# Decode attention in a two-layer decoder: where its query tiles are spread, when the second cache load goes out, and how its partial results are combined

## The chip, the cores and the metric

The kernel runs on one core of one Trainium2 chip. The metric is the device time in microseconds (us) of one execution of the whole program. All data is float32.

## The reference

Two decoder layers are run for a prompt of 1024 tokens and for 8 sequences of 4 new tokens each (the sample group), which share all weights. The 32 new tokens and the prompt run through the same linear layers. A layer adds to x, in order, a token mixer, a cross attention and a mixture of experts. The token mixer has three parts (a pooling mixer, latent attention, gated linear attention "GLA"). What the change touches is the latent attention of the sample group:

```python
ckv_past = cache_ckv[l][page_table].reshape(DB, past_len, KV_LORA)   # 8 x 4096 x 128
kpe_past = cache_kpe[l][page_table].reshape(DB, past_len, ROPE_DIM)  # 8 x 4096 x 32
...
s = (jnp.einsum('bthc,blc->bhtl', ql, kc) + jnp.einsum('bthr,blr->bhtl', qp, kr)) * MLA_SCALE
s = jnp.where(k_pos <= pq, s, -jnp.inf)
p = jax.nn.softmax(s, axis=-1)
o_lat = jnp.einsum('bhtl,blc->bthc', p, kc)
yb = jnp.einsum('bthc,chv->bthv', o_lat, lw['w_uv'])
```

The keys are 4096 cached positions, gathered by page, and the 4 new ones; a sequence has 8 heads x 4 tokens = 32 query rows. The result goes, with the two other parts of the mixer, into the output projection.

## The kernel before

The engines' programs are written out by hand, one for each engine, in the order in which the engine runs them; semaphores tie them together. A layer (variable `l`) falls into numbered stages. At the end of stages 2, 3, 4, 5 and 9 `stage_end` makes TensorE, VectorE, ScalarE and GpSimd each drain and wait for all four; SyncE, which issues the plain DMAs, waits only where its program says so. `step.mark` counts an instruction, `step.sync` waits for all that were counted, calling `step(...)` does both. Most tiles are views (`view(at, ...)`) at hand-chosen addresses of one array, `arena`, so tiles of different stages share bytes. A TensorE product in float32 shows as two records in the trace, a transposition as one.

**Stage 3** is the GLA. GpSimd forms its operands, VectorE its scans. TensorE keeps its clock up in pauses with `keep_clock(bank, n)`: n products of the identity with ones into a bank that is free (L774). Beside it, stage 4 is prepared. The queries of the sample group, `q_dec` (128 latent columns on partitions, 8 sequences, 32 rows), must be there once more in a form in which 32 partitions of a key block meet 32 partitions of the query: for a key step b = 1 to 4 the tile pair `q8[b][x]`, x = 0 or 1, holds partitions 32(b-1) to 32b of `q_dec` four times, copy a in half a % 2 at partitions 32a; the rest is zero. `q8[0]` is the same for the rotary part. The pairs for b = 1 and 2 are written in stage 3 by SyncE's DMAs (`spread_q`, L606), those for b = 3 and 4 at the end of stage 3 by GpSimd (`spread_q`, L2824): it clears them, copies, and counts `g_zero` to 2. Around that GpSimd issues the gathers (indirect DMAs) of cache load 0 and, after the copies, of cache load 1 (`cache_load`, L2817: 2 MB of latent keys and 0.5 MB of rotary keys of one sequence). At the end SyncE stores the GLA states (L625); `states_stored` counts their landings.

**Stage 4** loops over the 8 sequences n. GpSimd issues cache load n (n >= 2) when the keys of n - 2 have begun to be turned, and from n = 4 on when the values of n - 4 are done, as there are four key buffers `ck`. VectorE turns the keys in five steps b (`turn_keys`, L2350) into three buffers `ct`. TensorE makes the scores of each step with `q8[b]` (`scores`, L1178); for n = 0 step 1 waits for the DMA'd spreads and step 3 for `g_zero` = 2. After n = 0 it makes the scores of the new tokens (`new_scores`, L1162), and VectorE, before it turns the keys of n = 1, their maxima (`new_maxima`, L2340). VectorE takes the maxima over the keys, ScalarE the exponentials; TensorE turns these and multiplies them with the keys: partial results `o_part[n]`, unnormalised, for 4 key groups x 32 rows on partitions.

The **tail** of stage 4 (TensorE from L1231) combines them. Maxima and sums go through TensorE's transposition and VectorE, and come back as weights: `w_sel` for the four key groups, `pn_w` for the new tokens. Then the products `w_sel` x `o_part` and `pn_w` x `ckv_tok` sum into rows of queries, which VectorE copies to `o_row`; two transpositions and a copy make `o_lat` (latent on partitions), and the eight products with `wuv` and a copy by ScalarE end the stage. Between these, `project` does pieces of the output projection of the next stage; they need nothing of the tail and fill TensorE's waits.

## Time and profile before

| | |
|---|---|
| median of 3 runs | 2510.03 us (2509.2 to 2511.72) |
| profiled execution | 2510.03 us, span of its instructions 2508.2 us |
| mean granted TensorE clock | 0.972 of full speed |
| busy share of the span | TensorE 92%, VectorE 47%, ScalarE 26%, GpSimd 19% |
| stage 4 in the profile | 516.3 to 607.4 us (layer 0), 1772.5 to 1863.7 us (layer 1) |

The profile is of one execution. PE is TensorE's products, PEld its weight loads, DVE is VectorE, ACT ScalarE, POOL GpSimd, SP SyncE; a name with q is the engine's sequencer, which also issues DMAs. In a timeline a row merges like instructions that follow each other; x is their number, and the bracket at the end is the idle time before them with what ended it. Ends of products are modelled, and a product's record is longer than its turn on the pipelined engine.

### The profile page before, as it was taken

How to read it: one execution, taken by the hardware profiler on the slowest of the kernel's cores; microseconds unless marked ns; L12 is line 12 of the kernel's file. 1: busy time of each engine (PE TensorE's matmuls, PEld its weight loads, DVE VectorE, ACT ScalarE, POOL GpSimd, SP SyncE). 2: the span in 40 equal slices, each digit the busy share in tenths (PEclk: the TensorE clock that was granted, in tenths of full speed). 3: DMA queues.
4: the chain of work that ended last, by engine and by line, in shares of the span. 5: the costliest groups of instructions: out<-in, count | busy, mean ns of one | idle time of the engine just before them, and what ended most of it. 6: DMA issues, size and time to landing. Idle time of an engine off the chain costs nothing.

```text
span 2508.2 us, 41476 instructions
## 1 busy us (share of the span) xinstructions
PE 2316.8 (92%) x17596; PEld 1367.6 (55%) x17596; DVE 1167.1 (47%) x2072; ACT 654.2 (26%) x1404; POOL 480.7 (19%) x590
## 2 busy tenths in 40 slices
PE   8999998889999999999899999988899999999985
PEld 5644556756666674333366445567566675733332
DVE  2364555974232354333253555559741432633334
ACT  1033444422102230111220334544220032211113
POOL 6003422520100001111260033225200000011113
PEclk9999999989999999999999999999899999999997
DMA  5001001163142148999830010011531421689996
GB/s 194 11 20 29 13 12 43 44 234 135 42 162 85 68 178 316 404 423 422 325 121 11 20 31 11 12 43 44 215 119 42 154 77 67 248 350 413 422 417 256
DMA packets 80289, 390.82 MB, mean 156 GB/s; under 512 B 20943, under 2 KB 25165, under 8 KB 60589
## 3 DMA queue, kind: packets, MB, share of 16 engines
q1 hardware_dynamic: 61948, 309.38, 32.2%
q0 software_dynamic: 17568, 76.57, 8.0%
q8 instruction: 143, 2.34, 0.4%
q10 hardware_dynamic: 576, 2.10, 0.2%
q14 instruction: 54, 0.43, 0.1%
HBM read 355.31 MB, written 41.41 MB: 158 GB/s over the span
## 4 chain that ended last, share of the span: by engine, by line
PE 74%; DVE 12%; issue 5%; ACT 3%; PEld 3%; DMA 1%; POOL 1%; POOLq 1%; PEldq 1%; SPq 0%; ACTq 0%; DVEq 0%
PE ps L1484 12%; PE ps L801 9%; PE ps L824 8%; PE ps L1508 6%; PE ps L1392 5%; PE ps L892 5%; PE ps L972 4%; PE ps L1192 4%; PE ps L984 3%; PE ps L1000 2%; PEld ps L824 2%; DVE arena L2225 2%; PE ps L950 2%; PE ps L1470 2%; PE ps L1214 1%
## 5 line engine op out<-in xcount | busy, mean ns | idle before, releaser
L1484 PE MATMUL ps<-arena 128*32 128x512 f32 x2304 | 319.4, 606 | 22.9 <-issue 17.1
L824 PE MATMUL ps<-arena,ring 128*128 128x352 f32 x936 | 279.6, 462 | 1.0 <-ACTq L489 1.0
L801 PE MATMUL ps<-x,ring 128*128 128x352 f32 x768 | 231.2, 463 | 10.8 <-DMA x<-in_x 9.3
L824 PEld LDWEIGHTS ps<-arena,ring 128*128 128x128 f32 x936 | 178.9, 191 | 99.8 <-issue 1.2
L2654 DVE COPY arena<-ps 128x1024 f32<-128x1024 f32 x44 | 53.9, 1224 | 340.4 <-PE ps L1470 340.4
L801 PEld LDWEIGHTS ps<-x,ring 128*128 128x128 f32 x768 | 146.8, 192 | 92.4 <-issue 12.7
L1484 PEld LDWEIGHTS ps<-arena 128*32 128x32 f32 x2304 | 93.0, 112 | 189.4 <-issue 189.4
L1508 PE MATMUL ps<-arena 128*32 128x512 f32 x1408 | 160.2, 595 | 3.9 <-ACT arena L1901 3.9
L2874 POOL DMA_INDIRECT arena<-xrow,arena x46 | 46.8, 1017 | 590.3 <-DVE arena L2629 318.5
L972 PE MATMUL ps<-arena 96*128 96x512 f32 (+3 forms) x384 | 145.2, 487 | 0.0
L1392 PE MATMUL ps<-arena,ring 128*128 128x352 f32 x384 | 117.7, 463 | 1.6 <-DVE arena L2487 1.6
L1670 ACT ACTIVATE ring<-ps 128x512 f32<-128x512 f32 (+2 forms) x192 | 87.1, 490 | 121.6 <-PE ps L984 121.6
L892 PE MATMUL ps<-arena,x 128*128 128x512 f32 x256 | 115.9, 614 | 2.2 <-ACT arena L1618 2.2
L1484 PE MATMUL ps<-ring,arena 128*32 128x512 f32 x512 | 116.8, 610 | 0.0
L1192 PE MATMUL ps<-arena 64*32 64x256 f32 x2560 | 89.9, 414 | 22.0 <-DVE arena L2359 12.8
L984 PE MATMUL ps<-consts,ring 128*128 128x128 f32 x576 | 89.1, 282 | 22.2 <-ACT ring L1675 9.1
L1675 ACT ACTIVATE ring<-ps,nmax 128x128 f32<-128x128 f32 (+7 forms) x128 | 94.5, 740 | 52.9 <-DVE nmax L2128 52.4
L2359 DVE STREAM_TRANSPOSE arena<-arena 128x1024 f32<-128x1024 f32 x80 | 95.4, 1224 | 24.9 <-PE ps L1192 22.4
L2126 DVE TENSOR_TENSOR ps<-ps,consts 128x128 f32<-128x128 f32 x128 | 38.3, 299 | 146.3 <-PE ps L972 145.4
L1896 ACT ACTIVATE arena<-ps 128x256 f32<-128x256 f32 x44 | 16.9, 383 | 333.1 <-PE ps L1484 333.1
L2127 DVE TENSOR_REDUCE nmax<-ps 128x1 f32<-128x128 f32 (+7 forms) x128 | 97.0, 758 | 4.4
L1392 PEld LDWEIGHTS ps<-arena,ring 128*128 128x128 f32 x384 | 71.8, 190 | 46.0 <-issue 6.8
(470 smaller groups left out, 3675.1 us busy)
## 6 DMA issues: line engine op xcount, KB each, us to landing
arena<-in_w_gu SPq DMA_DIRECT2D x52, 2048.0 KB, 13.9
arena<-in_w_dn SPq DMA_DIRECT2D x64, 1024.0 KB, 12.1
ring<-in_ring SPq DMA_DIRECT2D x56, 512.0 KB, 3.7
ring<-in_w_gu SPq DMA_DIRECT2D x12, 2048.0 KB, 13.2
arena<-yrow SPq DMA_DIRECT2D x16, 1024.0 KB, 9.4
arena<-in_mem_k SPq DMA_DIRECT2D x16, 512.0 KB, 7.2
arena<-in_mem_v SPq DMA_DIRECT2D x16, 512.0 KB, 9.2
xrow<-arena SPq DMA_DIRECT2D x16, 512.0 KB, 8.3
```

Source lines behind the costliest of these rows:

```text
L801: mm = pe.matmul(ps[:, PIECE_BANKS[n % len(PIECE_BANKS)], 0:CH], ring[:, j % RING, k, :], x[:, k, tok], start=k == 0, stop=k == KT - 1)
L824: mm = pe.matmul(ps[:, (j % 2) * NCH + c, 0:CH], ring[:, j // per, (j % per) * units + k, :], src[:, k, tok], start=k == k0, stop=k == uni ...
L892: mm = pe.matmul(ps[:, 6 + t % 2, :], x[:, k, t * P:t * P + m], wvg[:, k, :], start=k == 0, stop=k == KT - 1)
L972: mm = pe.matmul(ps[:, bank + at // 512, 0:end - at], q_h[0:QK, b, qb * P:(qb + 1) * P], k_h[0:QK, b, at:end], start=True, stop=True)
L984: mm = pe.transpose(ps[:, bank, (kb % 4) * P:(kb % 4 + 1) * P], prob[:, e, kb * P:(kb + 1) * P], ident)
L1192: mm = pe.matmul(ps[ND * g:ND * (g + 1), 4 + 2 * (n % 2) + h, 256 * x:256 * (x + 1)], q8[b][x][r, n, :], ct[r, m % NCT, 8 * g:8 * (g + 1), ...
L1392: mm = pe.matmul(ps[:, (j % 2) * NCH + c, 0:CH], ring[:, slot, (j % 2) * XH + k, :], co[:, k, tok], start=k == 0, stop=k == XH - 1)
L1484: mm = pe.matmul(ps[r, 2 + n % 2, :], xb_t[:, n % 2, k, r], w_gu[e % NW][:, k, :], start=k == 0, stop=k == KT - 1, skip_group_check=True)
L1508: mm = pe.matmul(ps[r, 4 + f, :], h_t[:, k, r], w_dn[e % NW][:, k, f * 512:(f + 1) * 512], start=k == 0, stop=k == 1, skip_group_check=True)
L1675: act.activation(prob[:, e, 0:w], ps[:, 2 * e:2 * e + 2, :].rearrange("p a n -> p (a n)")[:, 0:w], ACT.Exp, bias=nmax[:, e, 1:2], scale=ML ...
L2127: step(dve.reduce_max(nmax[:, e, 0:1], sc, AX))
L2359: dve.transpose(ct[:, m % NCT], keys).then_inc(ct_ready, 1)
```

## The change

- Each pair `q8[b]` becomes one tile in which the halves x are interleaved per sequence (`[DB, 2, ND]`), so a spread writes runs of 32 columns, 32 columns apart.
- GpSimd's `spread_q` goes. The tiles for b = 3 and 4 lie elsewhere; GpSimd clears them in stage 4, after it has issued cache load 1, and SyncE spreads them by eight DMAs once `g_zero` is 2. TensorE's step 3 of n = 0 waits for these DMAs.
- Cache load 1 moves from the end of stage 3 to stage 4, behind the wait for `states_stored`. Key buffers and several small tiles move to other addresses.
- In the tail, the transposed result is made at once, with `o_part[n]` and `ckv_tok` as the weights and `w_sel` and `pn_t` as the moving operand. `pn_t` is the transposed `pn_w`, by two transpositions and a copy; `o_row`, its copy and two transpositions go. `project(1, 0)` is no longer cut in two but stands whole behind the combination, and `keep_clock` comes in at two places.

The diff, without some renamed addresses and the matching line of `q_pe`:

```diff
+        q8 = [view(at, DB, 2, ND) for at in (SC + 2560, SC + 1536, SC + 2048, SC + 4096, SC + 4608)]
...
-        ck = [view(at, BLK, P) for at in (XN, XN + 13312, XN + 5120, XN + 9216)]
+        ck = [view(at, BLK, P) for at in (XN, XN + 5120, XN + 9216, XN + 13312)]
...
@@ SyncE @@
                     for a in range(4):
-                        sp.dma_start(q8[b][a % 2][KROW * a:KROW * (a + 1)], q_dec[KROW * (b - 1):KROW * b]).then_inc(kr_or_q_moved, 16)
+                        sp.dma_start(q8[b][KROW * a:KROW * (a + 1), :, a % 2, :], q_dec[KROW * (b - 1):KROW * b]).then_inc(kr_or_q_moved, 16)
...
                     sp.dma_start(outs["gla_s"][bass.ds(l, 1), :, h].rearrange("a b k v -> (a k) b v"), d_state[rows, :, cols]).then_inc(states_stored, 16)
+                sp.wait_ge(g_zero, 2)
+                for b in (3, 4):
+                    spread_q(b)
@@ TensorE @@
-                    if n == 0 and b == 1:
-                        pe.wait_ge(kr_or_q_moved, 48 + 16 * 8)
-                    if n == 0 and b == 3:
-                        pe.wait_ge(g_zero, 2)
+                    if n == 0 and b >= 1:
+                        pe.wait_ge(kr_or_q_moved, 48 + 16 * (8 if b <= 2 else 16))
...
                 project(0, 0)
+                keep_clock(2, 6)
                 pe.wait_ge(pd_ready, DB + 1)
...
-                project(1, 0, (PART_K,))
+                keep_clock(4, 4)
                 pe.wait_ge(tail_dve, 7)
+                for g in range(2):
+                    mm = pe.transpose(ps[:, 6, 64 + g * ND:64 + (g + 1) * ND], pn_w[0:ND, 4 * g:4 * g + 4, :].rearrange("p b k -> p (b k)"),
+                                      ident[0:ND, 0:ND])
+                mm.then_inc(tail_pe, 1)
+                pe.wait_ge(tail_dve, 8)
                 pe.wait_ge(o_kept, DB)
                 for n in range(DB):
-                    pe.matmul(ps[ND * (n % 4):ND * (n % 4 + 1), (4, 7)[n // 4], 0:P], w_sel[:, n, :], o_part[n],
-                              start=True, stop=False, skip_group_check=True)
-                pe.wait_ge(tail_dve, 8)
-                for n in range(DB):
-                    mm = pe.matmul(ps[ND * (n % 4):ND * (n % 4 + 1), (4, 7)[n // 4], 0:P], pn_w[:, n, :], ckv_tok[0:ND, :],
-                                   start=False, stop=True, skip_group_check=True)
+                    r = slice(ND * (n % 4), ND * (n % 4) + ND)
+                    out = ps[:, 4 + n % 4, (n // 4) * ND:(n // 4 + 1) * ND]
+                    pe.matmul(out, o_part[n], w_sel[:, n, :], start=True, stop=False)
+                    mm = pe.matmul(out, ckv_tok[r, :], pn_t[r, n // 4, :], start=False, stop=True)
                 mm.then_inc(tail_pe, 1)
-                project(1, 0, range(PART_K + 1, KT))
-                pe.wait_ge(tail_dve, 9)
-                for g in range(2):
-                    mm = pe.transpose(ps[:, 4, 256 + g * P:256 + (g + 1) * P], o_row[:, g, :], ident)
-                mm.then_inc(tail_pe, 1)
+                project(1, 0)
@@ VectorE @@
-                dve.tensor_copy(o_row, ps[:, 4:8:3, 0:P]).then_inc(tail_dve, 1)
+                step.sync()
+                dve.tensor_copy(pn_t, ps[:, 6, 64:64 + 2 * ND].rearrange("p (g q) -> p g q", g=2)).then_inc(tail_dve, 1)
                 dve.wait_ge(tail_pe, 6)
-                dve.tensor_copy(o_lat, ps[:, 4, 256:512].rearrange("p (b h t) -> p h b t", b=DB, h=H)).then_inc(tail_dve, 1)
+                dve.tensor_copy(o_lat[:, :, 0:4, :], ps[:, 4:8, 0:ND].rearrange("p b (h t) -> p h b t", h=H)).then_inc(tail_dve, 1)
+                dve.tensor_copy(o_lat[:, :, 4:8, :], ps[:, 4:8, ND:2 * ND].rearrange("p b (h t) -> p h b t", h=H)).then_inc(tail_dve, 1)
@@ GpSimd @@
                 cache_load(0)
-                pool.wait_ge(g_dve, 1)
-                step.mark(pool.memset(view(Q8[3], 2 * DB, ND), 0.0))
-                step.mark(pool.memset(q8[4][0], 0.0))
-                step(pool.memset(q8[4][1], 0.0))
-                pool.wait_ge(ck_full[0], 32)
-                step.mark(spread_q(3))
-                spread_q(4).then_inc(g_zero, 1)
-                pool.wait_ge(g_zero, 2)
-                cache_load(1)
...
-                for n in range(2, DB):
-                    if n == 2:
+                for n in range(1, DB):
+                    if n == 1:
                         pool.wait_ge(states_stored, 16 * (DB + 4 + 2 * GH))
...
                     cache_load(n)
+                    if n == 1:
+                        step.mark(pool.memset(q8[3], 0.0))
+                        step.sync()
+                        pool.memset(q8[4], 0.0).then_inc(g_zero, 1)
```

## Rows read from the trace of the kernel before

**Rows 1.** The page's chain that ended last, shares by engine.

```profile
...
PE 74%; DVE 12%; issue 5%; ACT 3%; PEld 3%; DMA 1%; POOL 1%; POOLq 1%; PEldq 1%; SPq 0%; ACTq 0%; DVEq 0%
...
```

**Rows 2.** Timeline at the seam of stages 3 and 4: start, length, engine, operation.

```profile
...
515.03 1.85 SPq L625 DMA_DIRECT2D out_gla_s<-arena  x4
...
516.28 0.23 DVE L2339 COPY arena<-arena 128x128 f32<-128x128 f32 x1 [1.28 <-POOLq L489]
516.42 4.69 DVE L2359 STREAM_TRANSPOSE arena<-arena 128x1024 f32<-128x1024 f32 x4
...
519.07 0.94 POOL L2820 DMA_INDIRECT arena<-in_cache_ckv,page_i  x1 [10.39 <-DVE arena L2359]
520.31 0.94 POOL L2820 DMA_INDIRECT arena<-in_cache_kpe,page_i  x1 [0.30 <-issue]
...
```

**Rows 3.** Timeline of TensorE at the start of stage 4.

```profile
...
517.81 6.61 PE L1192 MATMUL ps<-arena 64*32 64x256 f32 x160 [3.61 <-DVE arena L2359]
...
527.25 0.24 PE L1169 MATMUL ps<-arena 32*32 32x32 f32 x2
530.24 6.35 PE L1192 MATMUL ps<-arena 64*32 64x256 f32 x128 [2.75 <-DVE arena L2359]
...
```

**Rows 4.** Windows around two restarts: window, length, busy times, granted clock, DMA.

```profile
...
516.00:522.00 6.00, 4.19 (x80) 2.54 (x88) 5.26 (x6) 0.00 (x0) 1.87 (x2) 0.50 0.48 90
522.00:524.00 2.00, 2.00 (x80) 1.47 (x72) 0.82 (x1) 0.00 (x0) 0.00 (x0) 0.98 0.94 385
608.00:610.00 2.00, 2.00 (x5) 1.10 (x4) 0.00 (x0) 0.00 (x0) 0.00 (x0) 0.50 0.58 109
...
```

**Rows 5.** Timeline of GpSimd in stage 3, a clear of 512 columns.

```profile
...
500.30 0.52 POOL L2835 MEMSET arena<- 128x512 f32 x1 [11.23 <-DVE arena L2308]
...
```

**Rows 6.** Timeline of SyncE at the start of stage 3.

```profile
...
420.78 5.14 SPq L609 DMA_DIRECT2D arena<-arena  x8
...
```

**Rows 7.** DMA from 519 to 530, one cache load: busy tenths in 40 slices, queue.

```profile
...
DMA  2000009570196696969999695918999811100000
...
q0 software_dynamic: 288, 2.62, 64.2%
...
```

**Rows 8.** DMA in the expert stage from 1013 to 1021: packets by queue.

```profile
...
q1 hardware_dynamic: 241, 2.57, 78.1%
q0 software_dynamic: 240, 0.70, 21.8%
...
```

**Rows 9.** DMA from 514 to 519, the state stores (queue q1).

```profile
...
DMA  5899989953211006984598559855886100000000
...
q1 hardware_dynamic: 1088, 0.26, 29.4%
...
```

**Rows 10.** Timeline of the tail of stage 4, TensorE and VectorE.

```profile
...
595.36 1.45 PE L1176 MATMUL ps<-arena,ring 128*128 128x352 f32 x4
596.64 0.27 PE L1236 MATMUL ps<-consts,arena 128*8 128x128 f32 x1
...
602.73 0.86 PE L1176 MATMUL ps<-arena,ring 128*128 128x352 f32 x2
...
604.10 0.64 PE L1255 MATMUL ps<-arena,rope 32*32 32x128 f32 x16
...
606.26 0.66 PE L1265 MATMUL ps<-arena 128*64 128x32 f32 x16 [0.52 <-DVE arena L2398]
607.40 3.30 PE L824 MATMUL ps<-arena,ring 128*128 128x352 f32 x5 [0.49 <-ACTq L489]
...
603.18 0.40 DVE L2393 TENSOR_TENSOR rope<-rope,ps 32x256 f32<-32x256 f32 x1
...
```

**Rows 11.** Timeline of TensorE in stage 3, clock-keeping products.

```profile
...
493.65 3.74 PE L777 MATMUL ps<-consts 128*128 128x128 f32 x32
...
```

**Rows 12.** Timeline of TensorE, the two last transpositions of stage 3.

```profile
...
513.89 0.31 PE L1157 MATMUL ps<-consts,arena 32*128 32x32 f32 x2 [0.24 <-DVE arena L2243]
...
```

**Rows 13.** Waits from 500 to 620: who for whom, us in total, times, longest.

```profile
...
PE ps L1192 <- issue: 5.5, 3, 2.1
...
```

44 lines of the change are left out of this document (18 added, 26 removed).

## The prediction

> **What bounds the kernel now.** I read the page first: the chain of work that ended last is 74% TensorE and 12% VectorE [rows 1]. So the question for every edit is whether TensorE's stream, or the hand-over it waits for, moves. The diff touches decode attention (stage 4 of each of the two layers), its ends and the end of stage 3. I then read the timeline of these stretches in layer 0; layer 1 repeats them, so each price counts twice.
>
> At the seam VectorE starts stage 4 at 516.28, 1.28 us after its last work, released by GpSimd's drain [rows 2]. SyncE had issued the four state stores from 515.03, and GpSimd issued the next pair of cache loads at 519.07 and 520.31 [rows 2]. The profile credits that wait to VectorE's keys, but of its four transpositions from 516.42 to 521.1 [rows 2] the first, which alone is waited for, ends by 517.7; what came last is the landing of the stores, 2.6 us after the last was issued (near 516.4). TensorE runs the five score steps of batch 0 from 517.81 without a break, then the scores of the new tokens until 527.49, then waits 2.75 us for VectorE and goes on at 530.24 [rows 3]. The clock is at 0.50 of full speed (1.2 of 2.4 GHz) while it restarts and full from 522 [rows 4]. A score step is 32 records. Four of them took 6.35 us mostly at the low clock [rows 3], 1.6 us each; so step 3 starts near 517.8 + 3 x 1.6 = 522.6.
>
> **The change at the front of stage 4.** Queries for steps 3 and 4 are now spread by eight DMAs of SyncE. Their order is: state stores land, GpSimd issues cache load 1, clears two buffers, releases SyncE; SyncE issues; they land; TensorE's step 3 starts. In the kernel before, all of it lay in stage 3.
>
> The start: 519.07, the same as now, since the stores are issued by an order that doesn't depend on the barrier. The issues of load 1 end at 521.25 [rows 2]. Two clears of 512 columns at 0.52 [rows 5] and their hand-overs: 522.5. SyncE's eight spreads of today took 5.14 us to issue, 0.64 each [rows 6]: 522.6 to 527.7. The first arrives at the engines about 1.2 us after its issue, near 523.8.
>
> What they meet there: GpSimd, free at 522.5, at once issues load 2 behind load 1 (its wait, one step of keys, is fulfilled). One load is 288 packets and takes 64.2% of 11 us, 7.1 us of every DMA engine; its packets set in 1.5 us after the issue, at 520.5 [rows 7]. Two back to back end near 534.6. The new layout of the query buffers (two head groups interleaved) cuts each spread's rows into pieces of 32 columns, 128 bytes: 32 x 8 = 256 packets for a spread, 16 per engine and one that signals, 136 for all eight.
>
> Who goes first? In the expert stage, where a GpSimd queue of 4 KB rows and SyncE's weight queue compete, 8 us hold 240 packets of the one and 241 of the other [rows 8]: one by one, whatever their size. Then the spreads get one small packet per large one while loads last. Of the 36 large packets per engine (2 x 288 / 16) about 5 have gone by 523.8 and 31 are left, so 105 small ones wait until 534.6 (and 0.6 us for the 31). Their price: the state stores' 1088 packets of 256 bytes take 29.4% of 5 us times 16 engines, 21.6 ns each [rows 9]; 105 x 21.6 = 2.3 us, perhaps half for 128 bytes. The stores' packets stop at 518.0 [rows 9] and GpSimd goes on at 519.07, 1 us for the signal. I take all landed at T = 537.5, between 534.6 + 0.6 + 1.2 + 1 and 534.6 + 0.6 + 2.3 + 1. Bounds: 529.7, if the spreads are served as they come (last issue at 527.1, 2.6 us to land as the stores); 540, if a small packet costs twice the row.
>
> The Trainium skill ("DMA: Bandwidth & Descriptors", Queues, rings and completion order) says that an engine round-robins between rings a packet at a time, typically 9 to 17 descriptors. By that rule the 17 of one spread would pass in one turn and T be the lower bound; it is the first rival below. The count of rows 8 agrees with taking turns but shows one descriptor per turn.
>
> From T on: TensorE has stood since 522.6; its stop at 514.2 [rows 12] was enough for 0.50 from 516 on [rows 4]. So steps 3 and 4 run at 1.6 each and part of the new scores is slow: 3.2 + 3.1 (from 524.42, where the scores end, to 527.49 [rows 3]) + 0.4 = 6.7. They end at 544.2 instead of 527.5: **16.7 us** per layer (8.9 at the lower bound, 19.2 at the upper). Behind them in VectorE's order stand the maxima of the new tokens and then all keys of batch 1, so nothing overtakes; load 3 is issued after the first of these and shifts with them. Loads 1 and 2 are late by 12 and 3 us against today but land before batches 1 and 2 ask for them, under this same wait. That cover costs them nothing.
>
> The barrier: GpSimd no longer drains a load in stage 3, so stage 4 can start up to 1.1 us earlier [rows 2]. It buys nothing: steps 0 to 2 end earlier and wait for the same T. Without the wait it would be worth 1.1. GpSimd's eight copies in stage 3 disappear; GpSimd had idled there. The early spreads of batches 1 and 2 get small packets too, but are needed 90 us later; the addresses moved and the copies that fill the first buffer keep their shapes. All nothing.
>
> **The change in the tail.** Six clock-keeping products (12 records) go in front of the transposes of the maxima. Today these follow projection 0 without a pause, 596.64 after 595.36 + 1.45 [rows 10]. Such products run 32 in 3.74 us, 0.112 each [rows 11]: 1.3 us, all on TensorE's path, since probabilities, last values and the result follow in its order; VectorE's softmax sums have slack. Below nothing isn't possible: the clock is full there, none is to be won.
>
> Then from the transposed weights at 602.73: eight records of clock keeping, 0.9, to 603.6, level with VectorE's two products (603.58 [rows 10]). New: two transposes of 32 rows, 0.31 [rows 12], and a small copy, with hand-overs 0.35: 604.3. The combination makes the transposed result at once, 16 products of 32 columns, 32 records; but each loads 128 columns of weights, which four groups of 32 did side by side before. Bounds: 0.09 each, as the new scores' 33 records in 3.1 us [rows 3], and 0.112 [rows 11]: 2.9 to 3.6, I take 3.2, to 607.5; today the two blocks end at 604.74 [rows 10]. VectorE's two half copies (the whole 256 columns cost 0.4 at such a row [rows 10]) hide under projection 1, now whole and in front of the output product: 1.45, to 609.0. From output product to the next stage stay 1.14 [rows 10]: 610.1 against 607.40, 2.7. The removed round trip, two transposes and a copy, is in this difference. With 1.3: **4.0 us** per layer, 3.3 to 5.
>
> In layer 0 the next stage now starts at 0.50 clock [rows 4], about 1.7 us lost in its first four. The new tail has TensorE busier just before the seam; I count these **1.7** as gained once, bounds 0 and 1.7.
>
> Sum: 2 x 16.7 + 2 x 4.0 - 1.7 = 39.7 us. The profiled execution took 2510.03 us with a span of 2508.2, and is itself the median of the runs. Forecast 2550, its own range 2542 to 2559 (T at 534 to 540, the tail's bounds).
>
> **Rivals.**
> 1. The small packets get through as they come: an engine passes all 17 of a spread in one turn. T = 529.7, delay 8.9. For it: no row shows 128-byte packets beside a load. Against: rows 8. 2 x 8.9 + 8.0 - 1.7 = 24.1: 2534. (This is the rule of the Trainium skill's page "DMA: Bandwidth & Descriptors" named above.)
> 2. The spreads cost more than T says: a small packet is dear, or loads 1 and 2 are slowed by two thousand of them and program fetches wait too. T past 540: 2 x 20 + 10 = 50 or more, 2560 and up.
> 3. The other side: the stage absorbs the delay, because not TensorE but something behind it sets its pace. The place: TensorE's idle time between batches, 3.61 + 2.75 [rows 3] and 5.5 us of "issue" in three gaps [rows 13], 11.9 per layer. If the front delay fell wholly into it, it would cost nothing, and any more would be gain. It decides only if T is the early one and nearly all goes: 2 x (8.9 + 4.0 - 11.9) - 1.7 = +0.3, 2510. Against: the chain runs through TensorE, and the two waits stand in series with the new one.
>
> **How the numbers follow.** Forecast 0.60; rival 1 0.27; rival 2 0.09; rival 3 0.04. The range 2531 to 2560 leaves out rival 2, rival 3 and a little of rival 1's lower side. The bound of what this kernel can tell from no change is 0.2%, 5 us. Rival 3 splits into faster 0.02 and same 0.02; all else is slower, 0.96.
>
> **What would show it.** In the profile after: a stop of TensorE inside batch 0's scores of about 15 us (7 for rival 1), released by a DMA into the arena; both clears after 521; SyncE's eight issues between 522 and 528; small packets in number only after 534; the clock at 0.50 after the stop; 12 records of clock keeping ahead of the transposes; the combination at 2.9 to 3.6 us. Wrong would be: step 3 starting before 529, later idle gaps that have gone, or cache loads that come late for batches 1 and 2.

## The result and the profile after

| | before | changed kernel |
|---|---|---|
| median | 2510.88 us (4 runs, 2509.20 to 2513.45) | 2572.86 us (4 runs, 2569.37 to 2576.91) |
| ratio | | 1.0247, 95% interval 1.0227 to 1.0266 |
| profiled execution | 2510.03, span 2508.2, clock 0.972 | 2552.38, span 2550.6, clock 0.965 |

The change costs 62 us, where 40 were forecast; the range ended at 2560. The one profiled execution of the changed kernel is some 20 us shorter than its four timed ones, which all had a mean clock of 0.960. So it must be read place by place, and its own total explains only part. Medians and ratios are of executions in the usual state; two of 24 executions of the kernel before on the third chip, 2702 and 3445 us at clocks of 0.867 and 0.646, are left out.

The chain has kept its bound and gained waits for a DMA, 3% against 1% (it answers to [rows 1]).

```profile
PE 73%; DVE 11%; issue 4%; ACT 3%; DMA 3%; PEld 2%; POOL 1%; SPq 1%; POOLq 1%; PEldq 0%; DVEq 0%; ACTq 0%
```

**The front** (answers to [rows 2, 3, 5, 6]): timeline of the changed kernel at the seam, layer 0.

```profile
514.64 0.31 PE L1158 MATMUL ps<-consts,arena 32*128 32x32 f32 x2 [0.24 <-DVE arena L2242]
...
517.42 5.38 PE L1191 MATMUL ps<-arena 64*32 64x256 f32 x96 [2.48 <-DVE arena L2358]
519.84 0.94 POOL L2822 DMA_INDIRECT arena<-in_cache_ckv,page_i  x1 [29.86 <-DMA out_gla_s<-arena]
...
522.02 0.54 POOL L2841 MEMSET arena<- 128x512 f32 x1
522.62 0.52 POOL L2843 MEMSET arena<- 128x512 f32 x1
523.17 10.71 SPq L607 DMA_DIRECT2D arena<-arena  x8
523.30 0.94 POOL L2822 DMA_INDIRECT arena<-in_cache_ckv,page_i  x1 [0.15 <-issue]
...
538.33 3.67 PE L1191 MATMUL ps<-arena 64*32 64x256 f32 x64 [15.53 <-DMA arena<-arena]
...
548.21 1.11 PE L1191 MATMUL ps<-arena 64*32 64x256 f32 x16 [2.75 <-DVE arena L2358]
```

TensorE has three score steps (96 records), stands 15.53 us for a DMA into the arena, makes steps 3 and 4, and batch 1 starts at 548.21. From the last transposition of stage 3 that is 33.57 us, against 16.35 before (513.89 to 530.24, [rows 3, 12]): 17.2 more. Layer 1 has 17.1 more. SyncE's eight issues take 10.71 us instead of 5.14: the first six follow each other at 0.6 to 0.7, the seventh comes 4.3 and the eighth another 2.4 later.

Packets by queue (q0 GpSimd's loads, q1 SyncE's spreads), from 527.5 to 535 and from 535 to 539; before 527 there is none of q1:

```profile
q0 software_dynamic: 392, 3.01, 97.1%
q1 hardware_dynamic: 405, 0.05, 4.4%
...
q1 hardware_dynamic: 1762, 0.21, 53.9%
q0 software_dynamic: 29, 0.07, 4.7%
```

As long as the loads run, small packets pass one for one with those of the loads, 414 of the 2176 until 535; 1762, 110 an engine, go through as the loads end and behind them.

**The tail** (answers to [rows 10]): timeline of TensorE, layer 0.

```profile
613.34 1.45 PE L1177 MATMUL ps<-arena,ring 128*128 128x352 f32 x4
614.63 1.50 PE L778 MATMUL ps<-consts 128*128 128x128 f32 x12
...
622.06 1.16 PE L778 MATMUL ps<-consts 128*128 128x128 f32 x8
...
623.77 0.41 PE L1258 MATMUL ps<-arena 128*128 128x32 f32 x2 [0.32 <-DVE arena L2396]
624.11 0.40 PE L1259 MATMUL ps<-arena 32*128 32x32 f32 x2
...
626.24 0.64 PE L1258 MATMUL ps<-arena 128*128 128x32 f32 x2
...
631.87 2.71 PE L1177 MATMUL ps<-arena,ring 128*128 128x352 f32 x4
...
636.04 4.41 PE L825 MATMUL ps<-arena,ring 128*128 128x352 f32 x14 [0.49 <-ACTq L487]
```

One row is one product (two records). L1258 is a product with `o_part`, L1259 one with `ckv_tok`; they alternate 16 times from 623.77 to 631.87, 8.1 us, 6.2 in layer 1. A product takes 0.335 us at first and 0.565 from 625.1 on, and `project(1, 0)` behind them 2.71 instead of 1.45. The granted clock shows why (windows of the changed kernel; the clock is the third figure from the end; answers to [rows 4]):

```profile
530.00:538.00 8.00, 0.00 (x0) 0.00 (x0) 0.00 (x0) 0.00 (x0) 0.00 (x0) 0.50 0.90 278
621.00:625.00 4.00, 3.69 (x56) 3.10 (x48) 0.96 (x3) 0.28 (x1) 0.00 (x0) 1.00 0.00 0
628.00:632.00 4.00, 4.00 (x16) 3.55 (x15) 0.02 (x1) 0.00 (x0) 0.00 (x0) 0.50 0.00 0
```

The whole tail, from `project(0, 0)` to the first product of stage 5, takes 22.70 us in layer 0 and 20.84 in layer 1, against 12.04 and 12.05: 10.7 and 8.8 more, where 4.0 were forecast.

The places where the two profiles drift apart, given as the start of the same work after minus before: last transposition of stage 3 +0.8, `project(0, 0)` of layer 0 +18.0, end of the tail +28.6, end of the experts of layer 0 +25.1, last transposition of stage 3 in layer 1 +18.0, end of its tail +40.9, end of the program +42.4. Between the stages that the diff touches, some 10 us are given back in this one execution; where is said under after_again.

### The profile page after: what moved, and what is told of

Read it like the earlier page. It is cut to its first block, busy times and chain, and to the rows that moved or that the text cites. A ratio compares the mean times of both kernels' runs of the same rounds, so it can differ in the third digit from the quotient of the medians.

```text
span 2550.6 us, 41562 instructions
## 1 busy us (share of the span) xinstructions
PE 2336.2 (92%) x17636; PEld 1385.2 (54%) x17636; DVE 1166.7 (46%) x2074; ACT 653.9 (26%) x1404; POOL 472.5 (19%) x574
## 4 chain that ended last, share of the span: by engine, by line
PE 73%; DVE 11%; issue 4%; ACT 3%; DMA 3%; PEld 2%; POOL 1%; SPq 1%; POOLq 1%; PEldq 0%; DVEq 0%; ACTq 0%
PE ps L1483 12%; PE ps L802 8%; PE ps L825 8%; PE ps L1507 6%; PE ps L1391 5%; PE ps L893 4%; PE ps L973 4%; PE ps L1191 3%; PE ps L985 2%; DVE arena L2224 2%; PE ps L1001 2%; PEld ps L825 2%; PE ps L951 2%; PE ps L1469 2%; DMA arena<-yrow 1%
## 5 line engine op out<-in xcount | busy, mean ns | idle before, releaser
L1483 PE MATMUL ps<-arena 128*32 128x512 f32 x2304 | 317.0, 602 | 21.9 <-issue 16.2
L2655 DVE COPY arena<-ps 128x1024 f32<-128x1024 f32 x44 | 53.9, 1225 | 336.3 <-PE ps L1469 336.3
L1674 ACT ACTIVATE ring<-ps,nmax 128x128 f32<-128x128 f32 (+7 forms) x128 | 94.5, 740 | 52.9 <-DVE nmax L2127 52.4
L2358 DVE STREAM_TRANSPOSE arena<-arena 128x1024 f32<-128x1024 f32 x80 | 95.9, 1227 | 21.5 <-PE ps L1191 17.3
```

Source lines behind the costliest of these rows:

```text
L1483: mm = pe.matmul(ps[r, 2 + n % 2, :], xb_t[:, n % 2, k, r], w_gu[e % NW][:, k, :], start=k == 0, stop=k == KT - 1, skip_group_check=True)
L1674: act.activation(prob[:, e, 0:w], ps[:, 2 * e:2 * e + 2, :].rearrange("p a n -> p (a n)")[:, 0:w], ACT.Exp, bias=nmax[:, e, 1:2], scale=ML ...
L2358: dve.transpose(ct[:, m % NCT], keys).then_inc(ct_ready, 1)
```

## The experiments

Differences are of medians, against the kernel before on the same chip (2505.3 us for the first eight, on two chips, 2507.3 for the last four). The ratio was not formed from the medians and can differ from them: front_only's 1.0133 is 33 us, where its medians are 38.8 apart. In the profiles three lengths were taken: **T**, from the last transposition of stage 3 to step 3; **B**, from the same transposition to batch 1; **tail**, as above. T and B count from the second transposition of its row, 0.1 us after the start of the row, from which 33.57 and 16.35 above are counted. Each has a value for layer 0 and one for layer 1. front_wide, front_hold2 and front_hold_both are made from front_only and have the tail of the kernel before; tail_no_keep, tail_grouped, tail_wide and tail_halves are made from tail_only.

| kernel | median us | difference | ratio, 95% interval | T | B | tail |
|---|---|---|---|---|---|---|
| before | 2505.3, 2507.3 | | | 8.5, 8.6 | 16.3, 16.4 | 12.1, 12.1 |
| changed (profile) | | | | 23.6, 23.5 | 33.5, 33.4 | 22.7, 20.8 |
| after_again | 2562.83 | +57.5 | 1.0209 (1.0168 to 1.0250) | 23.5, 23.8 | 34.2, 33.7 | 20.9, 21.8 |
| front_only | 2544.08 | +38.8 | 1.0133 (1.0094 to 1.0172) | 23.5, 23.6 | 32.9, 34.3 | 12.1, 12.1 |
| tail_only | 2528.03 | +22.7 | 1.0078 (1.0054 to 1.0102) | 10.2, 8.6 | 17.9, 16.3 | 22.1, 21.2 |
| tail_no_keep | 2524.21 | +18.9 | 1.0072 (1.0051 to 1.0094) | 8.6, 8.8 | 16.4, 16.6 | 19.5, 20.8 |
| tail_grouped | 2516.17 | +10.8 | 1.0051 (1.0034 to 1.0067) | 8.5, 8.6 | 16.3, 16.3 | 17.6, 15.4 |
| tail_wide | 2512.11 | +6.8 | 1.0018 (0.9997 to 1.0039) | 8.7, 8.5 | 16.4, 16.2 | 15.5, 15.5 |
| front_wide | 2534.59 | +29.3 | 1.0116 (1.0096 to 1.0136) | 22.1, 24.0 | 32.0, 33.8 | 12.1, 12.1 |
| front_hold2 | 2525.04 | +19.7 | 1.0078 (1.0057 to 1.0099) | 17.1, 17.5 | 26.9, 27.2 | 12.1, 12.1 |
| tail_halves | 2509.40 | +2.1 | 1.0016 (0.9999 to 1.0033) | 8.5, 8.5 | 16.3, 16.2 | 15.8, 15.8 |
| before_load1 | 2504.31 | -3.0 | 0.9991 (0.9976 to 1.0006) | 7.8, 7.1 | 16.6, 16.4 | 12.1, 12.1 |
| front_hold_both | 2523.63 | +16.3 | 1.0062 (1.0041 to 1.0083) | 12.2, 12.3 | 24.0, 24.0 | 12.1, 12.1 |
| after_mended | 2533.73 | +26.4 | 1.0105 (1.0082 to 1.0128) | 17.4, 17.3 | 27.2, 27.1 | 15.8, 15.8 |

### after_again: the changed kernel once more, for a second profile

> The changed kernel unchanged, to see where its timed runs (2569 to 2577 us) lose some 20 us against its profiled execution (2552.4 us). Theory A, the executions differ in how long TensorE's clock is held down, in stretches outside decode attention too: another profile has a mean clock near 0.960 and a span near 2570, with the same stop of 15.5 us before step 3 and the same 8 us combination. Theory B, the wait for the spreads is longer in those executions: the stop before step 3 is 20 us or more in each layer. Theory C, profiled executions differ from timed ones as such: span 2550 again and timed 2570.

This profiled execution took 2572.99 us and was the longest of its four. Its scores behind the stop in layer 0 (in layer 1 the stop is 15.74):

```profile
542.35 3.67 PE L1191 MATMUL ps<-arena 64*32 64x256 f32 x64 [15.39 <-DMA arena<-arena]
```

The stop is the same 15.4 to 15.7 us as in the first profile, so the spreads do not wait longer in this longer execution (theory B falls), and a profiled execution is not short as such (C falls). The combination is shorter than theory A said, 6.3 us in layer 0 instead of 8.1, as the clock fell later in it.

A span times one minus its mean clock is half the time at the low clock, and what the clock cost where TensorE was at work: 89 us in the one (2550.6 at 0.965), 105 in the other (2571.2 at 0.959), 16 of the 20.6 us between them. Most of the extra low stretches lie in stages that the diff does not touch. From the end of the experts of layer 0 to stage 3 of layer 1 the first profile had 1.00 (1240 to 1690), this one 0.98 (1250 to 1700):

```profile
1240.00:1690.00 450.00, 418.19 (x2194) 248.09 (x2183) 225.49 (x417) 157.61 (x307) 117.29 (x74) 1.00 0.16 54
```

```profile
1250.00:1700.00 450.00, 420.15 (x2170) 249.99 (x2172) 226.53 (x416) 157.09 (x306) 116.84 (x74) 0.98 0.15 50
```

The same sum tells the kernels apart. For 140 us around stage 4 of each layer, with both of its seams, the kernel before and then the changed kernel (first profile) have:

```profile
500.00:640.00 140.00, 123.32 (x2119) 81.67 (x2120) 81.23 (x104) 32.32 (x64) 18.80 (x26) 0.91 0.47 172
1757.00:1897.00 140.00, 123.89 (x2119) 81.03 (x2118) 78.65 (x99) 28.73 (x61) 18.19 (x25) 0.93 0.43 157
```

```profile
500.00:640.00 140.00, 110.09 (x2044) 74.24 (x2045) 73.12 (x100) 25.23 (x59) 14.43 (x17) 0.82 0.40 143
1774.00:1914.00 140.00, 111.72 (x2055) 74.99 (x2056) 73.63 (x99) 25.66 (x59) 14.53 (x17) 0.83 0.41 147
```

Length times one minus the clock, over both windows, is 22 us before, 49 in the changed kernel and 53 in after_again (0.80 and 0.82). The stops and the tails alone thus take the mean clock from 0.972 to about 0.961, and nearly half of that costs nothing, because TensorE stands in the stops. In everything else the sum is 48 us before, 39 in the first profile of the changed kernel and 53 in this one. So the first profile's 10 us given back are mostly a clock that happened to be up.

Theory A stands, but for the length of the combination. Why executions differ in this was not traced further.

### front_only, tail_only: the parts alone

```diff
 # front_only: the changed kernel with the tail of the kernel before
 # tail_only: the kernel before with the changed tail (and pn_t in the place of o_row)
```

> The changed kernel's front of stage 4 (interleaved query tiles, spreads for steps 3 and 4 by DMA, cache load 1 behind the stores) with the tail of before. By the profile of the changed kernel the front costs 17.2 us in layer 0 and 17.1 in layer 1, less up to 3 us of gaps that closed: 2541 to 2545. If the 20 us of the timed runs come with the front, 2560; if with the tail, 2542.

> The kernel before with the changed tail alone (clock keeping, transposed combination, projection in one piece). My prediction priced it at 4.0 us a layer less 1.7: 2516. The profile of the changed kernel has the tail at 22.70 us against 12.04 in layer 0 and 20.84 against 12.05 in layer 1, and a faster start of the next stage in layer 0: +17.7, 2528. If the 20 us of the timed runs come with the tail, 2545.

front_only has the stop of the changed kernel and B of 32.9 and 34.3; its +38.8 (interval 24 to 43) holds the forecast's 33.4. tail_only has the long tail in both layers, and its +22.7 (interval 14 to 26) shuts out the forecast's 6.3. The two add up to 61.5; the change as a whole measured 62.0 and 57.5. By the ratios they are 33.3 and 19.5 us, 52.9 together, against 52.4 for after_again. Either way the front is within its interval of the forecast and the tail is not, so the step that failed is in the tail. (T is 10.2 in layer 0 of tail_only because VectorE waited 2.80 us for GpSimd's drain there instead of 1.28, in stages that its diff leaves alone.)

### tail_no_keep: the tail without its clock keeping

```diff
-                keep_clock(2, 6)
...
-                keep_clock(4, 4)
```

> tail_only without the two groups of clock-keeping products. If these are on TensorE's path they cost 1.3 and 0.9 us a layer, so 2.5 to 4.5 us less than tail_only. Rival: they hold the clock for the combination behind them; without them it runs at the low clock from its start and the kernel is 2 to 6 us slower than tail_only.

3.8 us less by the medians, as expected from the prediction's price, but the intervals overlap nearly whole. The tail is 2.6 and 0.4 us shorter, and the clock falls in the combination all the same. The clock keeping is not the loss, and without it nothing was lost either, so the rival falls.

### tail_grouped and tail_wide: another order, and wider products

```diff
                 for n in range(DB):
 ...
-                    pe.matmul(out, o_part[n], w_sel[:, n, :], start=True, stop=False)
-                    mm = pe.matmul(out, ckv_tok[r, :], pn_t[r, n // 4, :], start=False, stop=True)
+                    pe.matmul(out, o_part[n], w_sel[:, n, :], start=True, stop=False, skip_group_check=True)
+                for n in range(DB):
 ...
+                    mm = pe.matmul(out, ckv_tok[r, :], pn_t[r, n // 4, :], start=False, stop=True, skip_group_check=True)
```

In both, the second group of sums in a bank starts before the first is closed, and both give other results than the kernel before; tail_halves, which closes each group first, does not. They serve to price the order only; the instructions are as many as in tail_only.

> The kernel before with the changed tail, and in the combination first the eight products with o_part (128 rows of weights), then the eight with ckv_tok (32 rows). In the profile of the changed kernel the alternating products follow each other at 0.335 us, 0.168 a record, where the prediction took 0.09 to 0.112; the clock then falls within the combination. Theory A, the alternation costs: each load of weights for one height of rows waits until the product with the other height is through. Then the grouped products run at 0.09 to 0.112 a record, the combination takes 3 to 3.6 us at full clock, some 2 us less a layer, and the time is about 4 us below tail_only, 2524. If the clock then stays up too, about 9 below, 2519. Theory B, a product with 128 columns of weights and 32 moving columns takes 0.168 a record in any order: same time as tail_only, 2528, and the same cadence. A mixed outcome (one kind quick, one slow) shows which product it is.

> tail_grouped with one difference: the eight products with o_part move 128 columns of w_sel (the weights of four sequences) instead of 32, so they make four times the output, of which one quarter is used. Theory B (the load of 128 columns of weights bounds these products): the wider product costs nothing, the eight take as long as in tail_grouped within 0.3 us. Theory A (the moving columns and hand-overs bound them): 96 more columns a record, twice 8 records, cost 16 x 0.04 = 0.6 us or more a layer at full clock. On the granted clock: if it falls in the combination because of what TensorE does in it, this version, whose products look like those of clock keeping, holds 1.00 through it, and the project behind takes 1.45 instead of 2.71; the time is then 4 to 6 us below tail_grouped. If it falls because of the gaps and small products ahead of the combination, the fall comes at the same place in both and the times agree within 2 us.

tail_only's combination starts like that of the changed kernel, 0.335 us a product. That of tail_grouped in layer 1:

```profile
1866.12 1.97 PE L1259 MATMUL ps<-arena 128*128 128x32 f32 x16 [0.32 <-DVE arena L2400]
1868.02 0.65 PE L1263 MATMUL ps<-arena 32*128 32x32 f32 x16
1868.60 1.45 PE L1176 MATMUL ps<-arena,ring 128*128 128x352 f32 x4
```

The same 32 records take 2.48 us in layer 1 (1866.12 to 1868.60) instead of 6.2 to 8.1. A record with `o_part` now takes 0.12, and the sixteen with `ckv_tok` take 0.58 together, 0.036 each. Their weights lie in four different strips of 32 rows; that they run beside each other, and can't with a product of full height between them, is my reading of the 0.036. Theory A holds for these products: the alternation costs. It is not the alternation of heights alone, though. The scores of the new tokens in the kernel before alternate between 128 and 32 rows of weights too, with 32 columns of weights, and go at 0.088 a record:

```profile
527.07 0.25 PE L1168 MATMUL ps<-arena 128*32 128x32 f32 x2
527.25 0.24 PE L1169 MATMUL ps<-arena 32*32 32x32 f32 x2
```

So alternating heights do not by themselves make a record take 0.168; here they come with 128 columns of weights. The runs do not separate the two further. In layer 0 the clock fell at 607.4, within the combination, and cost another 2.2 us in the tail; in layer 1 it did not fall. tail_wide (its products four times as wide):

```profile
606.43 2.05 PE L1259 MATMUL ps<-arena 128*128 128x128 f32 x16 [0.32 <-DVE arena L2401]
```

The width costs nothing (1.98 us from the first to the next kind against 1.97), so the moving columns do not set the pace of these products. That the load of the 128 columns of weights does is what is left, and was not tested by itself. `project(1, 0)` behind them takes 1.45; the clock stays at 1.00 through both tails. So the fall goes with what TensorE does in the combination, not with the gaps ahead of it, which are the same; this rests on two layers of one profile here and on tail_halves and after_mended below. Against tail_grouped the time is 4.1 us lower by the medians; the intervals overlap.

The Trainium skill ("TensorE: Matmul & The Clock Gate", Part 3: Packing small matmuls) says that a load of weights overlaps products in flight only when their groups of rows differ. The 0.036 a record of `ckv_tok` against 0.168 with the full-height products between them agrees. That they overlap only then does not go with tail_wide: its products all use the same 128 rows, and if the next load waited for the moving columns, 96 more of them would show. Here the measurement decides.

### tail_halves: the order mended, with the same sums

```diff
+                for g in range(2):
+                    for j in range(4):
+                        at = 256 * g + ND * (3 - j)
+                        pe.matmul(ps[:, 4 + j, at:at + P], o_part[4 * g + j], w_sel[:, 4 * g:4 * g + 4, :].rearrange("p n q -> p (n q)"),
+                                  start=True, stop=False, skip_group_check=True)
+                    for j in range(4):
+                        r = slice(ND * j, ND * j + ND)
+                        mm = pe.matmul(ps[:, 4 + j, 256 * g + 96:256 * g + P], ckv_tok[r, :], pn_t[r, g, :],
+                                       start=False, stop=True, skip_group_check=True)
```

> The kernel before with the changed tail, its combination in the order: four products with o_part, four with ckv_tok, and the same for the other four sequences; the products with o_part move 128 columns of w_sel, of which 32 are used. All that the reference wants is computed. If alternation between weights of 128 and of 32 rows is what costs (tail_grouped: 16 records with o_part in 1.97 us, 16 with ckv_tok in 0.58), this order, which alternates three times instead of fifteen, takes 2.6 to 3.3 us in the combination at full clock, the clock stays at 1.00 in it, and the tail is 3.5 to 4.5 us longer than before a layer, as the prediction had it for the change: 7 to 9 us over the kernel before, 2512 to 2514. Rival: the short time of tail_grouped and tail_wide came from their wrongly merged sums and not from the order; then it stands near tail_only, 2525 to 2528.

```profile
605.07 1.16 PE L1259 MATMUL ps<-arena 128*128 128x128 f32 x8 [0.32 <-DVE arena L2401]
606.15 0.42 PE L1263 MATMUL ps<-arena 32*128 32x32 f32 x8
606.51 1.16 PE L1259 MATMUL ps<-arena 128*128 128x128 f32 x8
607.60 0.42 PE L1263 MATMUL ps<-arena 32*128 32x32 f32 x8
607.95 1.45 PE L1176 MATMUL ps<-arena,ring 128*128 128x352 f32 x4
```

2.88 us at full clock, and the tail is 15.84 in both layers, 3.8 over before: the 4.0 of the forecast. The time is +2.1 by the medians, at most +8.3 by the interval; 7 to 9 had been expected. The two tails are 7.6 longer. Stage 5 starts at full clock in both layers here, where the kernel before starts it low in layer 0, which leaves 5.9; that is within the interval, and what the medians have below it is not told from chance. Nor is the full clock at that seam shown to come from the tail: front_only has the tail of the kernel before and starts stage 5 at 1.00 in layer 0 too. The rival falls.

### front_wide: the same bytes in runs of 1 KB

```diff
-        q8 = [view(at, DB, 2, ND) for at in (SC + 2560, SC + 1536, SC + 2048, SC + 4096, SC + 4608)]
+        q8 = [view(at, 2, DB, ND) for at in (SC + 2560, SC + 1536, SC + 2048, SC + 4096, SC + 4608)]
...
-                        sp.dma_start(q8[b][KROW * a:KROW * (a + 1), :, a % 2, :], q_dec[KROW * (b - 1):KROW * b]).then_inc(kr_or_q_moved, 16)
+                        sp.dma_start(q8[b][KROW * a:KROW * (a + 1), a % 2], q_dec[KROW * (b - 1):KROW * b]).then_inc(kr_or_q_moved, 16)
```

> front_only with the query tiles kept as two halves, so that a spread moves runs of 256 columns (1 KB) instead of 32 columns (128 bytes): some 3 packets an engine and spread instead of 17, 24 instead of 136 for all eight. Theory A, as predicted: one packet of SyncE's queue passes for each large packet of the cache loads, so what counts is the number of packets, not their bytes. While about 31 large packets an engine are left, all 24 get through before the loads end; the last spread lands 1 to 2.6 us after its issue, between 528 and 532 in layer 0, the stop is about 7 to 9 us instead of 15.5, and the time is 2 x 6 to 8 = 12 to 16 us below front_only, 2530. Theory B, the spreads wait for the loads whatever their packets are, because their bytes or the queue's setup is what is shared: T stays near 537.5 and the time within 4 us of front_only, 2544.

Packets from 525 to 535 and the issues and scores around them, layer 0:

```profile
q0 software_dynamic: 455, 3.26, 82.9%
q1 hardware_dynamic: 384, 0.26, 8.4%
```

```profile
521.50 5.03 SPq L607 DMA_DIRECT2D arena<-arena  x8
...
535.25 3.67 PE L1191 MATMUL ps<-arena 64*32 64x256 f32 x64 [14.78 <-DMA arena<-arena]
```

My expectation of 7 to 9 us was wrong, and for a reason in its arithmetic, not in the mechanism. SyncE's issues are back to 5.03 us: with fewer packets, or with one load (front_hold2 below), the 10.71 is gone, so it was most likely the queue backing up behind many small packets and two loads. But T moved by -1.4 and +0.4 only. 24 packets an engine (384) are left in SyncE's queue, and the first went at 525.3, when some 28 of the loads' packets an engine (455) were still to come. One for one, they need nearly all of these: they were through at 534.6. In layer 0 only the rest that followed the loads is gone, 1.4 us, and in layer 1 not even that. To get ahead of the loads there must be far fewer packets than theirs, or no loads. The medians differ by 9.5 us with overlapping intervals; T in the profiles accounts for 1.4 of it at most, and the rest is no effect of the packets that a trace shows.

### front_hold2 and front_hold_both: loads held back

```diff
 # front_hold2
+                    if n == 2:
+                        pool.wait_ge(kr_or_q_moved, 48 + 16 * 16)
 # front_hold_both: the clears ahead of load 1, then
+                        pool.wait_ge(kr_or_q_moved, 48 + 16 * 16)
```

> front_only, but GpSimd issues load 2 only when all spreads have landed; load 1 goes out as before. Theory A, the spreads pass one for one with the large packets: with load 1 alone some 13 large packets an engine are left when the first spread arrives, so 13 small ones pass beside them and the rest at 13 to 20 ns each from about 528 on; all have landed by 531 to 532, the stop is 9 to 10 us instead of 15.5, the time 10 to 13 us below front_only, 2532. Load 2 lands 10 us later, which batch 2 doesn't notice. Theory B, the stop is set by SyncE's issues, which came late on their own and not because of the queue: T stays within 2 us of 537.5 and the time within 4 of front_only. If T falls but the time does not, something behind batch 0 takes it back.

> front_only, with the two clears first and both cache loads held back until all spreads have landed, so nothing shares the DMA engines with the spreads. It leaves the serial chain alone: state stores land, two clears, eight issues of SyncE, landing. Theory A (chain plus alternation): GpSimd starts at the same 518.4 to 519.5, SyncE issues from 2 us later (1.1 for the clears, no load ahead) for 5.1 us, and the last lands 2 us after its issue: step 3 starts at 528 to 529, the stop is 6 to 7 us instead of 16. But load 1 is issued only then and takes 12 us to land, so batch 1's keys come at 540 to 541 and batch 1 waits a new way: batch 1 starts at 543 to 545, no earlier than in front_hold2 (541.3). Time 2525 to 2532. Theory B, load 1's lateness is covered: then batch 1 follows at 539 and the time is 2518 to 2520.

front_hold2, then front_hold_both (whose stage 3 ended 2.7 us later):

```profile
522.81 5.38 SPq L607 DMA_DIRECT2D arena<-arena  x8
531.52 3.67 PE L1191 MATMUL ps<-arena 64*32 64x256 f32 x64 [9.06 <-DMA arena<-arena]
```

```profile
529.29 3.67 PE L1191 MATMUL ps<-arena 64*32 64x256 f32 x64 [4.97 <-DMA arena<-arena]
...
539.81 3.50 DVE L2358 STREAM_TRANSPOSE arena<-arena 128x1024 f32<-128x1024 f32 x3 [2.01 <-DMA arena<-in_cache_kpe,page_i]
541.11 4.13 PE L1191 MATMUL ps<-arena 64*32 64x256 f32 x96 [4.85 <-DVE arena L2358]
```

Holding load 2 brings T from 23.5 to 17.1 and 17.5 and the time from +38.8 to +19.7, 19 us less where 10 to 13 were expected; B in both layers accounts for 13, and by the ratios it is 14. Holding both brings T to 12.2, and now a second wait appears: VectorE stands 2.01 us for load 1 and TensorE 4.85 for VectorE in front of batch 1 (2.75 before, [rows 3]). This is the serial chain alone: 3.7 us over before in T, 7.7 in B. The stop is 5.0 and 4.2 us, where 6 to 7 were expected, and batch 1 comes 3 us earlier after the transposition than in front_hold2, where no gain was expected. The time is that of front_hold2 within the intervals, and at 2523.6 lies between what the two theories gave. Both runs bear out theory A's account of the stop, the serial chain and the contention. Load 1's lateness takes back a part of the gain, neither all (theory A) nor nothing (theory B). Load 2 was issued at 532.15 in front_hold2, 9 us later than in the changed kernel, and the batches behind are no longer for it (64.4 and 65.8 us from the start of batch 1 to `project(0, 0)`, 65.1 and 65.3 before).

### after_mended: both repairs in the changed kernel

> The changed kernel with both repairs: load 2 issued only when the spreads have landed (front_hold2) and the combination in the order of tail_halves with 128 moving columns. If front and tail add up and the two mechanisms are all there is: before (2505) + 19.7 (front_hold2) + 7 (tail_wide) = 2532, range 2526 to 2538, some 30 us below the changed kernel (2563 on the first chip). Rival: part of the changed kernel's loss lies in neither repair (the timed executions being longer than the profiled one); then 2545 or more.

The edits are those of front_hold2 and tail_halves. +26.4 us, 31 less than the changed kernel's +57.5; 2532 had been expected and 2533.7 came, on a chip whose kernel before is 2 us slower. Front and tail add up: B is 10.9 and 10.7 over before and the tail 3.8 twice, 29 us, less 1.7 for the seam. No third loss shows in the mended kernel. What remains is the serial chain, the spreads' contention with load 1 and the 3.8 us of the tail. It is still slower than the kernel before.

### before_load1: the earlier barrier alone

```diff
                 pool.wait_ge(g_zero, 2)
-                cache_load(1)
...
-                for n in range(2, DB):
+                for n in range(1, DB):
```

> The kernel before with one move: cache load 1 is issued as the first thing of stage 4 (without a wait for the state stores) instead of at the end of stage 3. Theory A: the barrier between the stages no longer waits for GpSimd's drain of that load, so stage 4 begins 1.1 to 1.3 us earlier in each layer, as it did in all kernels with the changed front; load 1 still lands before batch 1 asks for its keys near 527.6. Time 2 to 3 us below before. Rival: the state stores now share the DMA engines with load 1, packet for packet, and land some 5 us later, load 2 with them; if batch 2 or the barrier's own waits notice, the gain is gone or a loss of up to 5 us a layer stands in its place.

```profile
515.85 0.31 PE L1157 MATMUL ps<-consts,arena 32*128 32x32 f32 x2 [0.24 <-DVE arena L2243]
...
517.29 0.97 POOL L2820 DMA_INDIRECT arena<-in_cache_ckv,page_i  x1 [9.02 <-DVEq L489]
...
518.63 7.10 PE L1192 MATMUL ps<-arena 64*32 64x256 f32 x158 [2.48 <-DVE arena L2359]
...
529.49 0.94 POOL L2820 DMA_INDIRECT arena<-in_cache_ckv,page_i  x1 [9.99 <-DMA out_gla_s<-arena]
```

The barrier opens 1.1 us earlier, as predicted (scores 2.78 us after the row of the last transpositions instead of 3.92). But batch 1 follows after 16.6 and 16.4 us as it did after 16.3 and 16.4: the five steps start earlier and take longer, 7.98 us instead of 6.54 to the first product behind them. A part is the clock. From 522 to 524 it is 0.53 here, with the restart at 518.63; before it was 0.98 there, with the restart at 517.81 [rows 3, 4]:

```profile
522.00:524.00 2.00, 2.00 (x48) 1.25 (x40) 1.25 (x1) 0.00 (x0) 0.00 (x0) 0.53 0.97 408
```

The steps have one more us at the low clock for it, 0.5 of the 1.4 us. In layer 1 (7.81 us instead of 6.50) they have no more low clock than before. What both layers have is pauses of TensorE towards the end of the steps for which the profile names no releaser (0.36 and 0.86 us in front of records of L1192), and which the kernel before does not have there; load 1 is running beside them, but their cause is open. Half of the rival came true without a price that shows: load 2 waits for the state stores until 529.49 instead of 519.07, and VectorE waits no longer for keys than before (0.6 us between 500 and 620, before 2.1). Against before the time is -3.0 us by the medians, and the interval reaches from -6.0 to +1.5: not told from no change. None of the kernels is shown to be quicker than the one before.

## Why the prediction was wrong

**The front was right in its mechanism and its price.** Load 1 at 519.84 (predicted 519.07, with all of this profile 0.8 later), the clears behind it, the issues from 523.17 (522.6), T at 538.33 (537.5), the stop of 15.5 us, 17.2 and 17.1 us a layer (16.7). The alternation read from [rows 8] is seen beside a load of 16 KB packets as well, and the first rival (T at 529.7) is out. This is where the Trainium skill's rule ("DMA: Bandwidth & Descriptors", Queues, rings and completion order) of 9 to 17 descriptors a turn and the trace differ: the measurement decides, and it shows one for one (392 and 405). Two details were missed. The issues took 10.71 us, and not 5.14. And the first small packet came at 527.2, 4.0 us after its issue, where 1.2 were taken, so 26 an engine passed beside the loads and not 31. That T came out all the same is in part luck: the loads ended a little later than forecast too, and 110 were left for the 105 of the forecast. A small packet costs 19.6 ns (53.9% of 4 us on 16 engines for 1762), close to the 21.6 of the row and not half of it.

**The seam did not hold.** The earlier barrier bought nothing, as predicted. The 1.7 us counted as gained at the start of stage 5 came in layer 0 of the first profile (clock 1.00 from 636 to 638), but in layer 1, where the kernel before has 1.00, the changed kernel has 0.50 (1904.6 to 1907.6), so the net is nothing or a loss, outside the bounds of 0 and 1.7. In after_again layer 0 starts low as well (0.50 from 639.4 to 642.4), and so does tail_only. front_only, with the old tail, starts at 1.00 (623.2 to 626.2). A busier tail is not what decides it.

**The step that failed is the price of the combination in the tail**, "2.9 to 3.6, I take 3.2". It measured 8.1 and 6.2 us. Two things are in it. The cadence: the bounds of 0.09 and 0.112 a record came from products with 128 columns of weights of one kind behind each other [rows 11], or from ones that alternate but have 32 columns of weights [rows 3]; the new products have 128 columns and alternate between weights over all 128 rows and over 32, and at full clock take 0.168 a record, 5.4 us for 32. tail_grouped, with the same products in another order, needs 2.5, and tail_halves 2.9: the forecast's number, had the order been another. And the clock: in the alternating order it fell within the combination in both layers of every profile that was read there, which costs 0.8 to 2.7 us in it, 1.26 more in `project(1, 0)` (2.71 for 1.45) and 0.4 in the output product. The forecast took full clock for granted, because two clock-keeping groups stood in front. Together: 22.70 and 20.84 us against the 16.0 forecast, 11.5 us over both layers. tail_halves, where both causes are taken away, has 15.84 twice; the other terms of the tail's sum were right. Why the clock falls in the one order and not in the other was not traced.

**The rest of the miss** is in no trace. Of the 22.9 us between forecast and median, 11.5 are the tail's size, 0.9 the front's (34.3 for 33.4) and up to 1.7 the seam. Some 9 us are left. Front and tail measure 53.8 us in the first profile (17.2, 17.1, 10.7, 8.8); the change as a whole measured 57.5 us on the second chip, 52.4 by its ratio, which needs nothing more, but 62.0 on the first, with an interval from 57.0 to 66.8. Executions of one kernel differ by low stretches in stages that the diff leaves alone (after_again), and the kernel before has them as well (its runs on one chip went from 2499 to 2516 us, with clocks of 0.971 to 0.978). The lower clock of the changed kernel, 0.960 in four runs and 0.959 to 0.966 in four others, does not show that they are more frequent in it: its own stops and tails bring 0.972 down to 0.961. Whether the 9 us are such stretches, or chance, is open.

Rival 2 named the time that came, 2560 and more, but not its cause: T did not pass 540. That the time fell into its range is luck. Rival 3 is out; batches 1 to 7 take 65.1 us before and after in layer 0, and in layer 1 62.3 against 65.3; tail_grouped, which has no delay in front, has 62.7 there, so the 3 us are not an absorbed delay.

## What to carry to other kernels

A price per product holds for the sequence it was read in: before it is used for a new sequence, ask whether the weights' rows change from one product to the next while their loads are wide (128 columns here; alternating products with 32 columns went at 0.088 a record), and put products of one shape side by side. Small transfers that a critical step needs must be through before bulk loads are issued, since they go packet for packet with them, and counting packets on both sides tells beforehand how late they will be. A clock-keeping group in front of a stretch didn't keep the clock in it, and a wait saved in front of a restart need not come out behind it. A lower mean clock need not be a loss of its own: where an engine stands at the low clock it costs nothing.

## What the runs showed of the hardware that was not expected

- Products of full height alternating with products of 32 rows, each with 128 columns of weights and 32 moving ones, at a granted clock of 1.00: 0.335 us each (two records); in groups 0.25 and 0.07. With 32 columns of weights the same alternation takes 0.176 each.
- Behind a 128-column load of weights, 128 moving columns cost no more than 32 (1.98 and 1.97 us for 16 records).
- SyncE's eight issues of 272 small packets took 10.71 us beside two loads and 5.38 beside one; with 48 packets each, 5.03 beside two.
- State stores of 1088 packets, issued just ahead of a load, are held up by it: in before_load1 GpSimd saw their landing at 529.49, 12.5 us after their issue began (516.99), instead of 4.0 (515.03 to 519.07, [rows 2]).
